# Two transformer blocks in one kernel: the gate and up products grouped by width instead of alternating

## What was changed

The loop over k is split in two: the first holds the eight 512-column products with the waits for fresh activations, the second the eight 256-column ones. The products, their operands, their bank and the signal behind the last one stay.

```diff
                         for k in range(KD):
                             if fresh is not None and n == 0 and k % 2 == 0:
                                 pe.wait_ge(sem["xT_lo"], fresh + k // 2 + 1)
                             pe.matmul(bank(2 * r + n).rearrange("p (m s) -> p m s", m=2), w_h[:, k, fs], xT_hl[:, :, k, :],
                                       start=k == 0, stop=False, skip_group_check=True)
+                        for k in range(KD):
                             mm = pe.matmul(bank(2 * r + n)[:, 0:S], w_l[:, k, fs], xTh[:, k, :], start=False, stop=k == KD - 1,
                                            skip_group_check=True)
                     mm.then_inc(used[j], 1)
```

## The computation

```python
D_FF = 2816

def swiglu(x, w_gate, w_up, w_down):
    return (jax.nn.silu(x @ w_gate) * (x @ w_up)) @ w_down

for l in range(DEPTH_2):                       # DEPTH_2 = 2
    h = x + 0.5 * swiglu(rms_norm_2(x, ffn1_norm[l]), ffn1_gate[l], ffn1_up[l], ffn1_down[l])
    ...
    x = h + 0.5 * swiglu(rms_norm_2(h, ffn2_norm[l]), ffn2_gate[l], ffn2_up[l], ffn2_down[l])
```

## The kernel as it stood

| | us |
|---|---|
| median of 3 runs | 1650.57 |
| the profiled execution | 1649.89 |
| its span in the trace | 1648.1 |
| TensorE products busy (9,288) | 1442.5 |
| weight loads busy (9,288) | 1086.6 |
| VectorE busy | 886.9 |
| ScalarE busy | 746.8 |
| products of line 946, 1,408 of 512 columns, busy | 501.4 |
| products of line 948, 1,408 of 256 columns, busy | 395.9 |

### Profiler output for the unedited kernel

How to read it: one execution, slowest core, us unless ns; L and a number is a source line. 1 busy time by engine, 2 the same in 40 slices (tenths; PEclk the granted TensorE clock), 3 DMA queues, 4 the chain that set the end, 5 groups by cost and what they waited for, 6 DMA issues and landing times.

```text
span 1648.1 us, 23732 instructions
## 1 busy us (share of the span) xinstructions
PE 1442.5 (88%) x9288; PEld 1086.6 (66%) x9288; DVE 886.9 (54%) x1198; ACT 746.8 (45%) x864; POOL 47.0 (3%) x38
## 2 busy tenths in 40 slices
PE   7996878766666666899999999999999999999998
PEld 7895732211111111688889878888888889888887
DVE  4679642121211212576666767666766666766665
ACT  5564233222122221555554755444755454764443
POOL 0006300000000000000000000000000000000000
PEclk9998979899898999899999999999999999999999
DMA  7632499999999999765555336554656546346552
GB/s 233 187 103 73 182 424 426 428 427 429 429 428 428 429 427 428 248 213 194 179 178 179 129 128 205 192 190 153 206 180 196 185 137 213 111 154 204 184 197 76
DMA packets 164071, 400.16 MB, mean 243 GB/s; under 512 B 5752, under 2 KB 136232, under 8 KB 151592
## 3 DMA queue, kind: packets, MB, share of 16 engines
q1 hardware_dynamic: 162824, 397.74, 65.7%
q10 hardware_dynamic: 1184, 1.57, 0.3%
HBM read 398.23 MB, written 1.06 MB: 242 GB/s over the span
## 4 chain that ended last, share of the span: by engine, by line
PE 61%; DMA 26%; DVE 6%; ACT 4%; issue 2%; POOL 0%; SPq 0%; ACTq 0%; DVEq 0%; POOLq 0%
PE ps L946 20%; PE ps L948 10%; DMA ring<-w_expert_gate 8%; DMA ring<-w_expert_up 8%; PE ps L627 6%; DMA ring<-w_expert_down 6%; PE ps L629 6%; PE ps L628 6%; PE ps L847 2%; PE ps L602 2%; PE ps L603 2%; PE ps L604 2%; DMA ring<-w_in 2%; DMA raw_sb<-ffn_gate 1%; ACT w1h_sb L1190 1%
## 5 line engine op out<-in xcount | busy, mean ns | idle before, releaser
L946 PE MATMUL ps<-xT_both,wh_sb 128*128 128x512 f32 x1408 | 501.4, 400 | 4.1 <-DVE xT_both L1545 4.1
L1878 DVE TENSOR_TENSOR wl_sb<-raw_sb,wh_sb 128x2048 fp32r<-128x2048 f32 x162 | 371.1, 2292 | 169.7 <-ACT wh_sb L1333 169.5
L948 PE MATMUL ps<-xT_both,wl_sb 128*128 128x256 f32 x1408 | 395.9, 281 | 0.0
L1333 ACT ACTIVATE wh_sb<-raw_sb 128x2048 fp32r<-128x2048 f32 x162 | 309.0, 1909 | 60.3 <-PE ps L604 53.3
L946 PEld LDWEIGHTS ps<-xT_both,wh_sb 128*128 128x128 f32 x1408 | 265.3, 188 | 71.0 <-DVE xT_both L1545 5.2
L948 PEld LDWEIGHTS ps<-xT_both,wl_sb 128*128 128x128 f32 x1408 | 266.8, 189 | 1.4
L847 PE MATMUL ps<-ring,work 128*32 128x512 f32 x928 | 124.1, 661 | 62.3 <-DMA ring<-w_expert_up 31.6
L1855 DVE COPY work<-ps 128x512 f32<-128x512 f32 x32 | 33.0, 1071 | 240.8 <-PE ps L847 240.8
L627 PE MATMUL ps<-wh_sb,hidh_sb 128*128 128x512 f32 x384 | 152.0, 396 | 1.2 <-DVE wl_sb L1878 1.2
L1343 ACT ACTIVATE xT_sb<-ps 128x512 f32<-128x512 f32 x88 | 52.5, 597 | 217.6 <-PE ps L948 217.6
L629 PE MATMUL ps<-wh_sb,hidl_sb 128*128 128x512 f32 x384 | 150.2, 391 | 0.0
(11 more groups left out here) (319 smaller groups left out, 2079.4 us busy)
## 6 DMA issues: line engine op xcount, KB each, us to landing
raw_sb<-ffn_gate SPq DMA_DIRECT2D x44, 1024.0 KB, 5.4
raw_sb<-ffn_up SPq DMA_DIRECT2D x44, 1024.0 KB, 5.4
raw_sb<-ffn_down SPq DMA_DIRECT2D x44, 1024.0 KB, 4.8
ring<-w_expert_gate SPq DMA_DIRECT2D x20, 2048.0 KB, 45.7
ring<-w_expert_down SPq DMA_DIRECT2D x20, 2048.0 KB, 46.1
ring<-w_expert_up SPq DMA_DIRECT2D x18, 2048.0 KB, 46.3
work<-w_expert_up SPq DMA_DIRECT2D x11, 2048.0 KB, 45.0
raw_sb<-w_in SPq DMA_DIRECT2D x22, 1024.0 KB, 5.4
```

The costliest lines, as they stand in the source:

```text
L946: pe.matmul(bank(2 * r + n).rearrange("p (m s) -> p m s", m=2), w_h[:, k, fs], xT_hl[:, :, k, :], start=k == 0, stop=False, skip_group_che ...
L948: mm = pe.matmul(bank(2 * r + n)[:, 0:S], w_l[:, k, fs], xTh[:, k, :], start=False, stop=k == KD - 1, skip_group_check=True)
L1333: nc.scalar.activation(wh[j], raw[j], ACT.Copy).then_inc(sem["w_hi"], 1)
L1878: dve.tensor_tensor(wl[j], raw[j], wh[j].bitcast(F32), ALU.subtract).then_inc(raw_free[j], 1)
```

## Measured

The edit hardly moved the run time (-0.23%).

The kernel went from 1650.92 us to 1646.79 us (medians of 14 runs each, taken side by side), a ratio of 0.9977 with a 95% interval of 0.9969 to 0.9984. The profiled execution took 1647.88 us, its span is 1646.1 us (1648.1 before).

A forecast was written before the change was run, and what follows sets the result against it. It took TensorE's product stream in the feed-forward stages as the limit: 3.6 ns saved on each of 1,408 pairs is 5.1 us, so 1650.6 - 5.1 = 1645.5 us, between 1640.5 and 1651.5.

The forecast's parts named there:

- That TensorE is the limit and its pace is the time: Feed-forward stages: TensorE busy 193.70 of 195.00 us at granted clock 1.00, so the pace of its product stream sets the time.
- The price of a pair out of unmixed runs: Gate and up: one 512-column and one 256-column product cost 349.2 ns from unmixed runs, 3.6 ns less than a pair before.
- The 512-column part: Read from the down projection's 24 products standing together: 5.50 us, or 229.2 ns each.
- The 256-column part: Read from the second mixer's 55 products standing together: 6.60 us, or 120.0 ns each.
- The number of pairs: The saving per pair was applied to 1,408 pairs, nearly all on the path, giving 5.1 us.
- the loss at the start of a stage: First block of four feed-forward stages: 256-column products wait behind VectorE's last delivery, four times 0.7 us, 1653.5 us; slower: 0.07.
- The doubts of the prediction: Gate and up: slow starts of runs, or a 512-column product slow by itself, could leave no gain; within 0.2%: 0.36.
- That a run of eight would start slowly: Grouped gate and up: at 232.7 ns per 512-column product throughout, a pair costs 352.7 ns and nothing is gained.
- That the 512-column product over two halves is slow by itself: Gate and up: this product might carry the extra time wherever it stands, so the time stays.

## Afterwards

### Why the prediction was right, and where its sum was not

The main cause of the gain is the pace of TensorE's product stream. The down part, 24 products of 512 columns, stands between two gate-and-up calls of 32 pairs. In the 36 calls that follow a down part, alternating products held the stream for 236 ns (512 columns) and 117 ns (256 columns) in the mean; in runs of eight they hold it for 229 and 119, and a 512-column one settles at 226.7 ns after five products. Such a call fell from 11.29 to 11.15 us, 352.8 to 348.4 ns a pair. With widths made equal, but high and low weights still alternating, a product took 226.6 ns from the first to the last, so it is the mixture of widths and not the alternation of weights that the slow pace needs. The mixture does not always bring it: in ten blocks of eight pairs of the kernel before, none of them in a call that follows a down part, alternating pairs took 346.7 ns, as little as 226.7 + 120.0 ns of unmixed runs. What decides between the two paces is open.

- **That TensorE is the limit and its pace is the time: right.** Grouping everywhere but in the first feature block of a stage (its first eight pairs) took the kernel to 1644.01 us beside 1649.72, a ratio of 0.9961. In the trace, 36 calls shorter by 0.144 us and their down parts, 1.2 us in all, give 6.4 us.
- **The price of a pair out of unmixed runs, put at 349.2 ns: 348.4 measured.** The 512-column part, put at 229.2 ns, came out at 229.3, with some luck: it was the mean of a down part of 24 products with a slow start, and now three runs of eight in four start slowly. The 256-column part was put at 120.0 and is 119.1, because the first of each run is 6 ns shorter.
- **The number of pairs, put at 1,408, nearly all: 1,152 gained in full.** The second call of each stage took 11.41, 11.42, 11.27 and 11.26 us before and 11.31 after, as two of the four already stood in part at the faster pace. More a pair on fewer pairs gives 5.2 us, where 5.1 was expected.
- **Not in the sum: the down part.** It follows eight 256-column products now instead of an alternation, and takes 5.47 us instead of 5.50, 1.2 us over 36 of them.
- **The step that failed: the loss at the start of a stage.** It was told, with the right mechanism and nearly the right size (four times 0.7 us), but as an unlikely way to a slower kernel, and the sum left it out. It is no rare event: with the whole change it stands at the start of the second and the third stage, and with grouping at the starts alone at the fourth too. VectorE delivers a slice of low activations every 0.40 us, eight 512-column products that follow it take 2.91 us, and eight 256-column ones then stand behind them, so that the first block of the second stage takes 3.87 us instead of 3.16. Grouping at this place alone made the kernel 2.8 us slower, 1652.51 us beside 1649.72 (ratio 1.0017, interval 1.0008 to 1.0026).
- **The doubts of the prediction.** That a run of eight would start slowly was right, but the start is over after five products, so that a run takes 1.84 us and not 8 x 232.7 ns = 1.86. That the 512-column product over two halves is slow by itself was wrong: in one width it takes 226.6 ns.

The forecast of 1645.5 us stands 1.3 us from the measured 1646.79 in part by luck, as two errors work against each other: the gain was put at 5.1 us and is 6.4, and 2.8 us at the starts were not taken off. The difference, 3.6 us, agrees with the 4.1 us between the medians (1650.92 and 1646.79), whose ratio has an interval of 0.9969 to 0.9984, or 2.6 to 5.1 us.

### What to carry to other kernels

Where TensorE is the limit and products of two widths alternate, read their price from the distance between starts, in a stretch that follows the same neighbours, and compare it with runs of one width; if the pair is dearer, grouping by width can give that back, as in the inner steps here. The engine's total of busy time hid it here, 1442.5 and 1442.4 us, as other parts of the execution changed by as much. Where an engine delivers operands piece by piece, keep the work that needs only old operands between the waits: moved behind the last delivery it added 0.71 us to the path. A change that is right in the steady part and wrong in the first block is best split, as here: grouped inside, alternating at the start, 1644.01 us beside 1649.72.

### What was not expected of the hardware

- **Alternation has two rhythms.** In the kernel before, the second feature block of the first stage, eight pairs, took 2.77 us, 347 ns a pair, and the block at the same place in the second stage 2.82 us, 353 ns; both at a granted clock of 1.00. The timeline of TensorE, the first start of each block and the first start behind it:

```profile
680.21 0.39 PE L946 MATMUL ps<-xT_both,wh_sb 128*128 128x512 f32 x1
...
682.98 0.39 PE L946 MATMUL ps<-xT_both,wh_sb 128*128 128x512 f32 x1
...
975.62 0.40 PE L946 MATMUL ps<-xT_both,wh_sb 128*128 128x512 f32 x1
...
978.44 0.40 PE L946 MATMUL ps<-xT_both,wh_sb 128*128 128x512 f32 x1
```

In the faster one the distances are 230 and 117 ns throughout; the pair is then cheaper than in runs of eight (348.4). All 36 calls that follow a down part ran in the slower one. What sets the rhythm is open; a kernel that kept the faster one throughout was not run.
- **At the lower clock the overhead is gone.** In the first stage before, at a granted clock of 0.50 (1.2 GHz), 512-column products stood 426 ns apart from the next start and 256-column ones 214 ns, in proportion to the columns. At 1.00 (2.4 GHz), in unmixed runs, they stood at 226.7 and 120 ns, where half of 426 and 214 would be 213 and 107: 13 to 14 ns more a product. The Trainium skill, page "TensorE: Matmul & The Clock Gate", section "Wait — 56ns, not 53.3ns?", has a fixed cost that shows only at the higher clock, about 2.5 ns; the traces here agree with when it shows, but have 13 to 14 ns a product, and for this kernel the measurement decides.
- **A clock that fell in one stage of one execution.** At the start of the fourth stage after the change TensorE worked in pieces, waiting for VectorE, and its granted clock then fell. Windows of that stretch (PE busy second, clock third from the right), after the change:

```profile
1453.80:1455.00 1.20, 0.93 (x3) 0.50 (x4) 1.20 (x4) 1.20 (x4) 0.00 (x0) 1.00 0.00 0
1455.00:1456.00 1.00, 0.94 (x4) 0.39 (x3) 1.00 (x4) 1.00 (x2) 0.00 (x0) 1.00 0.00 0
1456.00:1457.00 1.00, 0.95 (x4) 0.54 (x3) 0.31 (x1) 1.00 (x2) 0.00 (x0) 0.60 0.00 0
1457.00:1458.00 1.00, 1.00 (x5) 0.90 (x4) 0.93 (x1) 1.00 (x4) 0.00 (x0) 0.50 0.00 0
```

The first block took 5.08 us there. With grouping at the starts alone the same stage kept the clock; the window of that kernel:

```profile
1459.00:1461.00 2.00, 1.90 (x8) 1.00 (x7) 1.24 (x4) 2.00 (x3) 0.00 (x0) 1.00 0.00 0
```

The block took 3.87 us. At the start of the second and third stage after the change TensorE waited in the same way and kept the clock. How often the clock falls there was not measured, so that nothing of the medians is put down to it; in the profiled execution it made that block 1.2 us longer than 3.87.
